# Reordered weight units and a tiled low-rank product in a hybrid attention block on eight cores

**Profile.** The page is one execution under the profiler, slowest core; times in us unless marked ns, Lnnn a source line. Parts: engine busy times, 40 slices in busy tenths (PEclk is TensorE's granted clock), DMA queues, the critical chain, the costliest instruction groups (busy, mean ns, idle before and its releaser), DMA issues.

```text
span 455.5 us, 5789 instructions; the slowest of 8 cores (450.9 to 455.5 us)
## 1 busy us (share of the span) xinstructions
PE 426.3 (94%) x2244; PEld 357.6 (79%) x2244; DVE 328.9 (72%) x435; ACT 293.1 (64%) x412; POOL 42.4 (9%) x44
## 2 busy tenths in 40 slices
PE   2959999889999999999999899999999999999993
PEld 2938898679988787888888688888777778888882
DVE  2558847983039587796974865874799999999874
ACT  4555567958950366466852964664866888687763
POOL 1100002522620000201202000200000000000000
PEclk9979999999999999999999999999999999999999
DMA  7999947874540211212605899989999899999961
GB/s 210 261 351 336 325 171 249 313 270 138 199 139 1 98 53 47 76 46 94 230 1 196 256 277 341 329 294 313 274 307 337 313 320 345 348 322 319 334 233 46
DMA packets 29371, 103.81 MB, mean 228 GB/s; under 512 B 3616, under 2 KB 3744, under 8 KB 29344
## 3 DMA queue, kind: packets, MB, share of 16 engines
q1 hardware_dynamic: 27504, 97.66, 64.9%
q10 hardware_dynamic: 1152, 4.19, 2.6%
q0 software_dynamic: 688, 1.58, 1.2%
HBM read 102.90 MB, written 0.52 MB: 227 GB/s over the span
## 4 chain that ended last, share of the span: by engine, by line
PE 66%; DVE 20%; DMA 5%; ACT 4%; SPq 2%; issue 1%; DVEq 0%; ACTq 0%
PE ps L606 18%; DVE wlo L1360 11%; PE ps L903 8%; PE ps L560 7%; PE ps L561 6%; PE ps L562 6%; DMA x_sub<-xtok 4%; PE ps L916 2%; PE ps L583 2%; PE ps L585 2%; PE ps L584 2%; PE ps L992 2%; PE ps L994 2%; PE ps L993 2%; ACT whi L1025 1%; PE ps L617 1%
## 5 line engine op out<-in xcount | busy, mean ns | idle before, releaser
L1360 DVE TENSOR_TENSOR wlo<-raw,whi 128x1024 fp32r<-128x1024 f32 x170 | 205.7, 1258 | 40.1 <-ACT whi L1025 39.5
L1025 ACT ACTIVATE whi<-raw 128x1024 fp32r<-128x1024 f32 x170 | 169.3, 1053 | 26.2 <-DMA raw<-wstream 24.4
L560 PE MATMUL ps<-wlo,h_hi 128*128 128x512 f32 x168 | 67.9, 404 | 10.2 <-DVE wlo L1360 10.1
L561 PE MATMUL ps<-whi,h_hi 128*128 128x512 f32 x168 | 66.1, 394 | 0.0
L562 PE MATMUL ps<-whi,h_lo 128*128 128x512 f32 x168 | 66.0, 393 | 0.0
L560 PEld LDWEIGHTS ps<-wlo,h_hi 128*128 128x128 f32 x168 | 31.9, 190 | 19.7 <-DVE wlo L1360 13.1
L562 PEld LDWEIGHTS ps<-whi,h_lo 128*128 128x128 f32 x168 | 32.0, 190 | 6.9
L606 PE MATMUL ps<-ht_lo,whi 128*128 128x512 f32 (+3 forms) x128 | 36.8, 369 | 0.0
L561 PEld LDWEIGHTS ps<-whi,h_hi 128*128 128x128 f32 x168 | 32.0, 191 | 5.9
L606 PE MATMUL ps<-ht_hi,whi 128*128 128x512 f32 (+3 forms) x128 | 35.3, 357 | 0.0
L606 PE MATMUL ps<-ht_hi,wlo 128*128 128x512 f32 (+3 forms) x128 | 35.2, 356 | 0.0
(11 more groups left out here) (255 smaller groups left out, 777.9 us busy)
## 6 DMA issues: line engine op xcount, KB each, us to landing
raw<-wstream SPq DMA_DIRECT2D x162, 512.0 KB, 7.2
xt_raw<-xt SPq DMA_DIRECT2D x8, 512.0 KB, 10.0
x_all<-xtok ACTq DMA_DIRECT2D x8, 512.0 KB, 5.3
raw<-xblk SPq DMA_DIRECT2D x8, 512.0 KB, 9.2
x_raw<-x3t SPq DMA_DIRECT2D x4, 256.0 KB, 8.2
x_sub<-xtok SPq DMA_DIRECT2D x2, 512.0 KB, 17.8
x<-xtok SPq DMA_DIRECT2D x1, 512.0 KB, 10.8
gain_sb<-gain SPq DMA_DIRECT2D x1, 512.0 KB, 12.7
```

Of the source, the lines that this page charges most:

```text
L560: pe.matmul(dst, x_hi[:, k, :], w_lo[:, kk, :], start=first, stop=False)
L561: pe.matmul(dst, x_hi[:, k, :], w_hi[:, kk, :], start=False, stop=False)
L1025: act.activation(whi[SLOT[u]][:, :], raw[SLOT[u]][:, :], ACT.Copy).then_inc(rounded, 1)
L1360: dve.tensor_tensor(wlo[s][:, :], raw[s][:, :], whi[s][:, :].bitcast(F32), ALU.subtract)\
```

**Timings so far.**

| | before |
|---|---|
| time, median of 3 runs | 460.52 us (459.61 to 460.76) |
| the profiled execution | 457.56 us, span of its slowest core 455.5 us |
| TensorE matmuls, busy | 426.3 us (94%) |
| VectorE, ScalarE, GpSimd busy | 328.9 us, 293.1 us, 42.4 us |
| first matmul | at 8.45 us |
| TensorE, all waits for a split unit | 10.7 us in 8 waits, the longest 5.5 us |
| busy in 80 to 100 us | TensorE 17.62 us, VectorE 19.94 us |
| busy in 240 to 260 us | TensorE 18.70 us, VectorE 11.30 us, DMA share 0.67 |
| busy in 260 to 300 us | TensorE 40.00 us, DMA share 0.99 and 1.01 |

**Task.**

```python
h = rmsnorm(x, norm1_g)
aq, ak, av, gq, gk, gv, gr, glr, ga, gb = split(h @ w_in)
# aq, ak, av: 3 groups (dilation 1, 4, 16) of 4 heads x 128; gq, gk: 4 x 128; gv, gr: 4 x 256; glr: 16; ga, gb: 1024
aq, ak = partial_rope(aq), partial_rope(ak)
attn_out = dilated_attention_mixer(aq, ak, av)
log_a = log_sigmoid(glr @ w_gate_lr + b_gate) / 16
o_gla = rmsnorm(gla_chunked(gq, gk, gv, log_a), gla_norm_g) * silu(gr)
mix = sigmoid(ga) * (attn_out @ w_branch_a) + sigmoid(gb) * (o_gla @ w_branch_b)
x = x + mix @ w_out
g, u = split(rmsnorm(x, norm2_g) @ w_ffn_in)
x = x + (silu(g) * u) @ w_ffn_down
return rmsnorm(x, norm_f_g)
```

**Change tried.** Five things are done at once. (1) The values of group 1 come right behind its keys and ahead of the linear queries, and the strided tokens are loaded behind those eight units. (2) Both halves of the output gate (`gr0`, `gr1`) stand ahead of the last linear keys. (3) Half of the second branch gate (`gb0`) stands ahead of the scores-times-x stage, the other half has one unit, not two, behind each of four steps of it. (4) The low-rank product takes the unrounded features with weights that carry the gain, in plain float32, in four column tiles for different slabs of the contraction, and a second product with a constant matrix adds the four; it runs inside the near keys. (5) The features' gain and rounding are one pass of ScalarE instead of two, and their remainder is taken on VectorE instead of GpSimd.

```diff
-WITH_VALUES = {c: [(f"gb{(c - 1) // 2}", (c - 1) % 2 * 2 + j) for j in range(2)] for c in range(1, 5)}
+WITH_VALUES = {c: [("gb1", c - 1)] for c in range(1, 5)}
...
-    for name in ("k1", "gq", "v1", "q1", "k2", "q2", "v2", "q0", "k0", "v0"):
+    for name in ("k1", "v1", "gq", "q1", "k2", "q2", "v2", "q0", "k0", "v0"):
         add(name, 4)
-    for name, parts in (("gk0", 1), ("gk1", 1), ("gk2", 1), ("gr0", 4), ("gk3", 1), ("gr1", 4), ("ga0", 4), ("ga1", 4)):
+    for name, parts in (("gk0", 1), ("gk1", 1), ("gk2", 1), ("gr0", 4), ("gr1", 4), ("gk3", 1), ("ga0", 4), ("ga1", 4), ("gb0", 4)):
...
+START_UNITS = FIRST["gq"]
...
-SCORES_FROM, SCORES_UNTIL = FIRST["gr1"], FIRST["ga0"] + 2
+SCORES_FROM, SCORES_UNTIL = FIRST["gk3"], FIRST["ga1"]
...
-            load_unit(4)
-            load_unit(5)
+            for n in range(STEP, START_UNITS):
+                load_unit(n)
             for t in range(2):
 
                 sp.dma_start(x_sub[t][:, :], xtok[t]).then_inc(x_sub_loaded[t], 16)
...
-                pool.tensor_tensor(ht_lo[:, c, :], xt_raw[:, c, :], ht_hi[:, c, :].bitcast(F32), ALU.subtract)\
-                    .then_inc(ht_ready, 1)
...
             first_keys()
+            values("v1", [(4, consts_set, 2), (5, consts_set, 2)], residue_tiles(h3_hi), residue_tiles(h3_lo), {})
+            pe.wait_ge(diag3_ready, 1)
+            spread_rows(diag3[:, :, :].rearrange("p t n -> p (t n)"), 7, SUB, rows3_done)
             own("gq", 0)
...
+            def low_rank():
+
+                pe.wait_ge(turned_copied, 2)
+                pe.wait_ge(glr_weighted, 2)
+                for k in range(KC):
+                    pe.wait_ge(xt_loaded[k], 16)
+                for h in range(2):
+                    for k in range(2):
+                        for part in range(4):
+                            c = 4 * k + part
+                            mm = pe.matmul(ps[part * 32:(part + 1) * 32, 1 + h, :],
+                                           glr_w[:, c, :, :].rearrange("p a r -> p (a r)"),
+                                           xt_raw[:, c, h * HALF:(h + 1) * HALF], start=(k == 0), stop=(k == 1))
+                mm.then_inc(glr_done, 1)
+
+            def fold_low_rank():
+
+                pe.wait_ge(o_copied, 2)
+                pe.wait_ge(glr_scaled, 1)
+                for half in range(2):
+                    mm = pe.matmul(bank(half), fold[:, :], glr_full[:, half * HALF:(half + 1) * HALF], start=True, stop=True)
+                mm.then_inc(glr_folded, 1)
...
-                 features_ready=ht_ready, after={0: turn_last_queries, 1: second_probs, 3: second_output, 7: spread_rstd})
+                 features_ready=ht_ready, after={1: turn_last_queries, 2: second_probs, 3: low_rank, 4: second_output, 6: spread_rstd,
+                        7: fold_low_rank})
...
-                   {3: lambda: gate_logits(0), 5: near_scores, 7: turn_near_probs})
+                   {1: lambda: gate_logits(0), 5: near_scores, 7: turn_near_probs})
...
-            gate_and_scores("gr0", 0, {2: (2, 0), 3: (2, 1)})
+            own("gr0", 0)
+            gate_and_scores("gr1", 1, {0: (2, 0), 1: (2, 1)})
             gla_keys(3, decayed(2, 0, (2, 3)))
-            gate_and_scores("gr1", 1, {2: (3, 0), 3: (3, 1)})
 
             pe.wait_ge(gk_read, 3)
-            gate_and_scores("ga0", 2, {0: (3, 2), 1: (3, 3)})
-            own("ga1", 3)
+            gate_and_scores("ga0", 2, {1: (3, 0), 3: (3, 1)})
+            gate_and_scores("ga1", 3, {0: (3, 2), 2: (3, 3)})
+            pe.wait_ge(gate_r_ready, 1)
+            own("gb0", 0)
...
-                act.activation(xt_raw[:, c, :], xt_raw[:, c, :], ACT.Copy, scale=gain1[:, c:c + 1]).then_inc(ht_gained, 1)
-                act.wait_ge(ht_gained, c + 1)
-                act.activation(ht_hi[:, c, :], xt_raw[:, c, :], ACT.Copy).then_inc(ht_rounded, 1)
+                act.activation(ht_hi[:, c, :], xt_raw[:, c, :], ACT.Copy, scale=gain1[:, c:c + 1]).then_inc(ht_rounded, 1)
...
+            def split_all(c):
+
+                dve.wait_ge(ht_rounded, c + 1)
+                if c == KC // 2:
+                    dve.wait_ge(multiplied, LAST_BORROWER + 1)
+                dve.scalar_tensor_tensor(ht_lo[:, c, :], xt_raw[:, c, :], gain1[:, c:c + 1], ht_hi[:, c, :].bitcast(F32),
+                                         ALU.mult, ALU.subtract).then_inc(ht_ready, 1)
...
             ahead("v2")
+            split_all(0)
             ahead("q0")
+            split_all(1)
 
             mask_scores(2, 2, residue_scores(1), p12, mask12[:, 1, :], 2 * HEADS)
             rotate_queries(0, 3)
+            split_all(2)
+            split_all(3)
```

More of the change, by code:

```diff
@@ L243, in block_program @@
         p0 = sb("p0", 164, [P, HEADS, BAND])
-        rot0 = sb("rot0", 170, [ROPE, HEADS, NEAR])
+        rot0 = sb("rot0", 138, [ROPE, HEADS, NEAR])
         glr_full = sb("glr_full", 156, [P, S])
-        glr_w = sb("glr_w", 180, [P, KC, 4, 2, RANK], F32R)
+        glr_w = sb("glr_w", 188, [P, KC, 2, RANK])
+        fold = sb("fold", 181, [P, P])
         k_end = [sb(f"k_end{n}", 160 + 4 * n, [P, S]) for n in range(2)]
@@ L359, in block_program @@
         ht_rounded, ht_ready = sem("ht_rounded"), sem("ht_ready")
-        ht_gained = sem("ht_gained")
         squared, root, rstd_ready, diag_ready, rows_done, rstd_ready_b = (
@@ L371, in block_program @@
             sem(n) for n in ("below_ready", "lift_ready", "attn_ready", "attn_turned", "attn_rounded", "attn_split"))
-        glr_rounded, glr_split, glr_done, glr_scaled, glr_hi_ready, glr_ready = (
-            sem(n) for n in ("glr_rounded", "glr_split", "glr_done", "glr_scaled", "glr_hi_ready", "glr_ready"))
+        glr_weighted, glr_done, glr_copied, glr_scaled, glr_folded, glr_hi_ready, glr_ready = (
+            sem(n) for n in ("glr_weighted", "glr_done", "glr_copied", "glr_scaled", "glr_folded", "glr_hi_ready",
+                             "glr_ready"))
         gate_rounded, gate_split = sem("gate_rounded"), sem("gate_split")
@@ L432, in _ @@
                 load_unit(j)
-            load_unit(4)
-            load_unit(5)
+            for n in range(STEP, START_UNITS):
+                load_unit(n)
             for t in range(2):
                 sp.dma_start(x_sub[t][:, :], xtok[t]).then_inc(x_sub_loaded[t], 16)
-            for n in range(EARLY_SLOTS, UNITS):
+            for n in range(START_UNITS, UNITS):
                 load_unit(n)
@@ L485, in _ @@
             pool.wait_ge(ht_ready, KC)
+            pool.wait_ge(glr_done, 1)
             pool.dma_start(rope0[:, :, :], c_rope0).then_inc(near_loaded, 16)
@@ L496, in load_gate @@
                     .then_inc(gate_loaded, 16)
-            pool.wait_ge(glr_split, 1)
+            pool.wait_ge(glr_done, 1)
             load_gate(0)
@@ L657, in _ @@
             first_keys()
+            values("v1", [(4, consts_set, 2), (5, consts_set, 2)], residue_tiles(h3_hi), residue_tiles(h3_lo), {})
+            pe.wait_ge(diag3_ready, 1)
+            spread_rows(diag3[:, :, :].rearrange("p t n -> p (t n)"), 7, SUB, rows3_done)
             own("gq", 0)
-            pe.wait_ge(diag3_ready, 1)
-            pe.wait_ge(consts_set, 2)
-            spread_rows(diag3[:, :, :].rearrange("p t n -> p (t n)"), 7, SUB, rows3_done)
             def turn_linear_queries():
@@ L672, in turn_first_queries @@
                 turn([q_tok[:, h, :] for h in range(HEADS)], turn_in(6), q_turned)
-            values("v1", [(4, consts_set, 2), (5, consts_set, 2)], residue_tiles(h3_hi), residue_tiles(h3_lo),
-                   {4: turn_linear_queries})
             own("q1", 1)
+            turn_linear_queries()
             def residue_scores(g, b):
@@ L730, in second_output @@
                 residue_output(2, 0)
+            def low_rank():
[17 more added lines that the diff above has]
+                mm.then_inc(glr_folded, 1)
             def spread_rstd():
                 pe.wait_ge(diag_ready, 1)
+                pe.wait_ge(glr_copied, 1)
                 spread_rows(diag[:, :, :].rearrange("p t n -> p (t n)"), 1, S, rows_done)
@@ L928, in _ @@
                     if j == 0:
-                        pe.wait_ge(gate_r_ready, int(name[2]) + 1)
-                    token_unit(name, j, bank(int(name[2])), h3_hi[:, :, P:SUB], h3_lo[:, :, P:SUB])
+                        pe.wait_ge(gate_r_ready, 2)
+                    token_unit(name, j, bank(1), h3_hi[:, :, P:SUB], h3_lo[:, :, P:SUB])
             def turn_half(n, ready, src, signal):
@@ L1068, in query_rows @@
                 group_done(act, name)
[L1069 to L1072, removed]
+                act.wait_ge(q_turned, g - 1)
                 act.activation(q_tok[:, :, :], bank(b).rearrange("p (h n) -> p h n", h=HEADS), ACT.Copy,
@@ L1078, in query_columns, with second_values @@
                 act.activation(dst, bank(b), ACT.Copy).then_inc(q_ready, 1)
[L1080 to L1084, removed]
+            def second_values():
+                ahead("v2")
```

(118 more changed lines are left out.)

**After the run.** Run time went up by 0.51%.

| | before | changed |
|---|---|---|
| median (lowest to highest) | 459.52 us (457.56 to 463.72), 21 runs | 462.25 us (459.56 to 464.06, and two at 481.34 and 494.81), 21 runs |
| ratio to before | | 1.0051, interval 1.0032 to 1.0070 |
| the profiled execution | 457.56 us, slowest core 455.5 us | 461.14 us, slowest core 459.2 us |
| TensorE matmuls, busy | 426.3 us | 424.4 us |
| GpSimd busy | 42.4 us | 20.1 us |

In the two runs above 480 us, and in three of the kernel before beside the last experiments, one die ran at a lower clock; they are in no ratio, and without them the medians are 461.61 us here and 458.63 us there. The changed kernel is slower by half a per cent, though TensorE has 1.9 us less to do. The spans of the cores, from the view of all cores of the changed kernel, have moved apart; before they lay between 450.9 and 455.5 us.

A forecast was written before the change was run, and what follows sets the result against it. TensorE was taken to set the time, busy for 426.3 of 455.5 us. Terms: -5.5 - 1.5 + 1.5 - 2.0 + 1.0 - 1.0 = -7.5 us, giving 453.0 us, range 448.5 to 457.5.

The forecast's parts named there:

- the one on the output gates: TensorE from 240 to 260 us: output gate work ahead of the scores hides about 1 us of 1.3 us idle.
- The prediction's slower outcome: About 463 us if early feature splits delay second-group scores and the weight ring starves; slower by over 0.3%: 0.06.
- the ring of six slots: Weight ring in the lengthened gate stage: if it starves, the start's gain is given back at an already full DMA.
- The start: Strided tokens' load: 5.46 us TensorE wait gone, half-speed stretch mostly too, 5.5 + 1.5 us; 1.5 us taken back for DMA.
- The low-rank product: From 132.43 to 140.11 us: 7.7 us becomes about 3.8 us plus a 1.88 us fold, saving 2.0 us.
- the now open read of the near keys: Behind the fold: some 1 us shows of the 2.82 us read that the product hid.
- The splits moved from GpSimd to VectorE: Feature splits, 1.2 us each: cost where VectorE is full (80 to 100 us), but stop slowing it; counted zero.

The follow-up runs named there:

- the last experiments: Changed kernel unedited, 460.73 us, and with the gain's load moved behind the first value-weight unit, 455.75 us, on one chip with the kernel before, 458.63 us.

**Why the prediction was wrong.**

The forecast was 453.0 us, 7.5 us less than the first measurement of before (460.52 us); the kernel got slower instead, 462.25 against 459.52 us.

**The main cause is a wait that the change made the load list feel, without touching its line.** SyncE's list of weight loads also holds the load of the linear attention's gain, untouched by the diff, which waits for the last linear keys. Before, that wait cost nothing: the weight load ahead of it needed the slot of those same keys, and the gain's load went out within 0.04 us of it. The change puts the keys four units later in the order, directly ahead of the first branch gate. From then on the list stands at the gain's load for 18.7 to 19.5 us on every core and wakes with only four units loaded beyond the keys, not seven. On the slowest core the next unit landed 9.0 us after it was asked for, TensorE waited 4.90 us, and its granted clock was 0.72 from 250 to 260 us. With that one load moved later in the list, and nothing else, the kernel took 455.75 us beside 460.73 us for the unedited one on the same chip: the wait costs 5.0 us by the medians (3.3 us between the two profiled executions), and without it the change is a gain of 2.9 us over before (458.63 us there). The Trainium skill has the mechanism in "DMA: Bandwidth & Descriptors", section "Anatomy of one DMA — SWDGE (gpsimd) path": the DMA engines do not wait on semaphores, the issuing sequencer does so before it dispatches. That section is about loads that GpSimd issues. The trace agrees for SyncE: no load of its list starts in those 19 us.

**The step that failed** is the one on the output gates: it counted 1 us gained, because output gate work ahead of the scores would hide the last 1.3 us of idle TensorE from 240 to 260 us. It put the new order at no cost, looked only at TensorE's list and not at what the load list waits for. What came in its place: from the near attention to the first product of scores and x the cores took 90.2 to 96.7 us, against 82.2 us before plus the 5.4 us of moved matmuls, so the stage lost 2.6 to 9.1 us, by core. TensorE's waits for split units from 240 to 270 us grew from 1.3 us to between 2.7 and 7.2 us. Whether the step's own 1 us was there as well no run shows by itself. The nearest one has the gain's load moved and half of the second branch gate put back among the products of scores and x: it is 5.0 us slower than with that half ahead of them (472.67 against 467.67 us, on another chip), but 3.1 us of TensorE's 5.2 us wait there belong to the first x unit's late place in ScalarE's list.

The prediction's slower outcome, at 463 us with a chance of 0.06, is near the measured time, but in part by luck. It asked that the early splits of the features delay the scores of the second strided group, and that the ring of six slots starve in the gate stage. The first did not decide anything, as the near attention came 4.6 us earlier on the median core. The starving came, but from a wait in the load list and not from the number of slots or a full DMA (its share was 0.57 and 0.77 around the wait).

**The start** was counted as 5.5 us of wait and 1.5 us of half clock, less 1.5 us for the DMA. The mechanism was right: TensorE is busy for 19.39 of the 20 us that held 14.49 us before, at clock 1.00 and not 0.83. The size was off. The 5.46 us wait stood in the trace of the slowest core of that execution; on the other seven the longest wait for any split unit was 1.8 to 3.2 us. (It was the third linear-query unit that came late, not the fourth.) At the first scores of the strided groups the core with the longest span was 4.9 us ahead of its counterpart before (57.2 and 62.1 us), but the latest of the eight cores only 3.6 us (58.5 us) and the median core 2.0 us. The page of the slowest core shows the longest of eight waits, and a median time does not pay it in full. Why that core's load came late was not shown.

**The low-rank product** was counted as 3.8 + 1.88 us for 7.7 us, less 1 us for the now open read of the near keys. The trace has 3.64 + 1.88 us, and 1.39 us of open wait. The four column tiles run side by side: 32 instructions in 3.64 us, while the fold's four full-width ones, of 512 columns too, take 1.88 us, which by width alone would make 15 us. "TensorEngine Tiling (Array Packing)" of the Trainium skill, section "Theoretical Speedup", gives up to four times for 32 columns, and the trace agrees (4.1 times by these rows).

**The splits moved from GpSimd to VectorE** were counted as nothing, and on most cores they are: VectorE takes 1.28 us each where GpSimd took 2.37 to 3.46 us. On four cores TensorE now waits 1.0 to 1.8 us for one of them. From the first scores of the strided groups to the near attention the median core gained 2.6 us in all, more than the 1.0 us forecast for this part, so none of the loss of the median core lies here.

Sum by marks, on the core with the longest span: 4.9 us gained up to the first scores of the strided groups, 0.5 us more up to the near attention, 9.1 us lost in the gate stage: 3.7 us slower, which is the difference of the two spans (459.2 and 455.5 us). Without the wait the forecast would have missed too. The gain was 2.9 us and not 7.5 us: the start gave the median core 2.0 us in place of 5.5 us, and the gate stage still took 1.1 to 5.4 us more than before (88.7 to 93.0 us, less 82.2 and 5.4).

**What stays open**: which cores are hit. In the profiled execution the even cores had spans of 457.0 to 459.2 us and the odd ones 448.7 to 454.0 us, while the list stood about equally long on both; on core 1 ScalarE got its next unit 5.4 us after the list woke (235.27 to 240.68 us), on core 6 it took 9.8 us (239.66 to 249.42 us). In other executions the odd core of a pair was the slow one (453.8 and 461.7 us for cores 0 and 1 of one). That neighbours compete for the same memory fits, and "HBM Reference" of the Trainium skill, section "Specifications (TRN2)", has two cores share a domain's bandwidth; no run here had a core alone, so it is not shown. The remaining 1.1 to 5.4 us of the gate stage with the load moved was not taken apart either.

**What to carry to other kernels.**

When units are reordered in a shared, in-order load list, go through every wait in that list, small constants too, and count for each how many loads stand issued beyond the thing it waits for: that number is the real prefetch depth at that point, whatever the number of slots. Do the same with the lists of the engines that prepare the units, as one late unit there can hold work that does not need it. And read a wait for a load on all cores before it enters a sum.

**What the runs showed that was not expected.**

The wait ahead of the load of one small constant, with four units issued beyond the keys, cost 5.0 us in the changed kernel. Put at the same distance into the kernel before, it cost 13.2 us, as the lists of ScalarE and VectorE passed the delay on to products that did not use the late unit. And on its slowest core a unit of the kernel before lands in 4.3 us in the gate stage (median from 200 to 262 us, 3.2 to 8.3 us), while in the changed kernel the first one asked for when the list woke up took 9.0 us on the slowest core.
